# Expert gate and up weights loaded 1792 features wide, their sums in six banks, down products one stretch behind

### What is the reference?

```python
def moe_swiglu(x, router, wg, wu, wd):
    t = x.reshape(bsz * s, d)                       # 256 x 1024
    top_v, top_i = lax.top_k((t @ router).astype(jnp.float32), TOP_K)      # 2 of 8
    top_w = jax.nn.softmax(top_v, axis=-1)
    gate = jnp.sum(jax.nn.one_hot(top_i, N_EXPERTS) * top_w[..., None], axis=1)
    y = jnp.zeros((bsz * s, d), jnp.float32)
    for e in range(N_EXPERTS):                      # wg, wu: 1024 x 3584, wd: 3584 x 1024
        y = y + gate[:, e:e + 1] * swiglu_2(t, wg[e], wu[e], wd[e])
    return y
# swiglu_2(x, wg, wu, wd) = (silu(x @ wg) * (x @ wu)) @ wd
```

### What was edited?

Gate and up are loaded in rows of 1792 features (7168 B), 256 input features at a time. An expert is now two long stretches (`st`) of 14 tiles, and each is made in two rounds (`r`) of 512 input features: gate 0, gate 1, up 0, up 1. The gate sums of the 14 tiles lie in banks 0 to 2, the up sums in banks 3 to 5, and they stay there over both rounds. ScalarE and VectorE work once per long stretch, and the down products run in the two rounds of the next long stretch, from a copy that VectorE makes. The half of the gathered columns that a round needs is copied by ScalarE. What follows the last expert's last long stretch is its own load of down rows, in three parts. The first long stretch has no down products. The first load goes to slot 2 of the ring and half of the second with it. Gather, turning and scatter move into the loop, behind conditions on `e`, `st` and `r`.

The diff, cut:

```diff
+LW = 2 * EW
+LT = 2 * ET
+PER_BANK = 6
+BANKS = [(b, PER_BANK * b, min(PER_BANK, LT - PER_BANK * b)) for b in range(3)]
...
-        pieces = [ring_flat[:, j * GU:(j + 1) * GU] for j in range(4)]
-        pieces += [ring_flat[:, 4 * GU:4 * GU + ET_A * D], arena[:, LATE_AT:LATE_AT + ET_B * D]]
+        places = [[ring_flat[:, a:a + LW] for a in pair] for pair in
+                  ((12288, 12288 + LW), (12288 + 2 * LW, 0), (LW, 2 * LW), (6144, 6144 + LW))]
+        pieces = [ring_flat[:, 12288:12288 + 2 * LW], None, ring_flat[:, LW:3 * LW], ring_flat[:, 6144:6144 + 2 * LW],
+                  arena[:, LATE_AT:LATE_AT + ET_A * D], arena[:, LATE_AT + ET_A * D:LATE_AT + ET * D]]
+        last_down = [ring_flat[:, 12288:18432], ring_flat[:, 0:6144], ring_flat[:, 6144:8192]]
...
+        PIECE_SLOTS = [(2,), (0,), (), (1,)]
...
 SyncE:
-                for j, (w, kh) in enumerate(((gate, 0), (up, 0), (gate, 1), (up, 1))):
-                    place(j)
-                    sp.dma_start(pieces[j].rearrange("p (k n) -> p k n", n=EW),
-                                 w.rearrange("(k p) n -> p k n", p=P)[:, 4 * kh:4 * kh + 4, bass.ds(f0, EW)])\
-                      .then_inc(ex_loaded[j], 16)
+                def rows(w, m):
+                    return w[bass.ds(r * 512 + m * 256, 256), st * LW:(st + 1) * LW].rearrange("(k p) n -> p k n", p=P)
+                for j, (w, m) in enumerate(((inp["moe_w_gate_2"][0, e], 0), (inp["moe_w_gate_2"][0, e], 1),
+                                            (inp["moe_w_up_2"][0, e], 0), (inp["moe_w_up_2"][0, e], 1))):
+                    if j == 1:
+                        if not first:
+                            place(j)
+                        sp.dma_start(places[1][0], rows(w, m)[:, 0]).then_inc(ex_loaded[1], 16)
+                        if first:
+                            place(j)
+                        sp.dma_start(places[1][1], rows(w, m)[:, 1]).then_inc(ex_loaded[1], 16)
+                    else:
+                        place(j)
+                        sp.dma_start(pieces[j].rearrange("p (k n) -> p k n", n=LW), rows(w, m)).then_inc(ex_loaded[j], 16)
+                if downs is None:
+                    return
...
             def moe_pass(b):
+                for r in range(2):
+                    expert_round(0, 0, r, first=b == r == 0)
+                for s in range(1, 2 * N_EXP):
+                    before = ((s - 1) // 2, (s - 1) % 2)
...
+                        with sp.Fori(0, 2) as r:
+                            expert_round(s // 2, s % 2, r, downs=(*before, False))
...
+                for h in range(2):
+                    sp.dma_start(last_down[h].rearrange("p (q n) -> p q n", q=3),
+                                 down[LW + h * EW:LW + h * EW + 6 * P, :].rearrange("(q p s) n -> p q (s n)", q=3, s=2))\
+                      .then_inc(last_loaded[h], 16)
...
+                for h in range(2):
+                    a = LW + h * EW + 6 * P
+                    sp.dma_start(last_down[2][:, h * D:(h + 1) * D], down[a:a + P, :]).then_inc(last_loaded[2], 16)
...
 TensorE, the loop:
+                    with pe.Fori(0, N_LONG) as st:
+                        with pe.Fori(0, 2) as r:
+                            pe.wait_ge(xe_ready, t.up("xe_ready"))
+                            with pe.If(r == 0):
+                                pe.wait_ge(gate_read, e * 6 + st * 3 + (read0 + 1))
+                                pe.wait_ge(drained_dve, e * 4 + (d_dve - 4))
+                                clear((0, 1, 2))
+                            with pe.If(st == 1):
+                                with pe.If(r == 1):
+                                    pe.wait_ge(dve_to_pe, e + (d_perm + 1))
+                                    with pe.If(e < N_EXP - 1):
+                                        gather(0, 0, 2, 2 * CAP)
+                                        gather(0, 1, 5, 2 * CAP)
+                            sweep(0, 0, None, None, third=bank_2_read)
+                            sweep(1, 0, 0, gate_full)
+                            with pe.If(r == 0):
+                                pe.wait_ge(up_read, e * 6 + st * 3 + (up0 + 1))
+                                clear((3, 4, 5))
...
+                            sweep(2, 3, 1, None)
+                            sweep(3, 3, 2, up_full, own=True)
+                            with pe.If(e > 0):
+                                with pe.If(st == 1):
+                                    with pe.If(r == 1):
...
+                                        turn_places()
+                                        y_turn()
+                            with pe.If(e * 2 + st > 0):
...
+                                pe.wait_ge(hid_ready, t.up("hid_ready"))
+                                down(4, 0, ET_A, None)
+                            with pe.If(e > 0):
+                                with pe.If(st == 1):
+                                    with pe.If(r == 1):
...
+                                        for i in range(TT):
+                                            for c in range(2):
+                                                scatter_one(i, c)
+                            with pe.If(e * 2 + st > 0):
+                                down(5, ET_A, ET_B, 4, half_down).then_inc(ex_released[5], 1)
...
 VectorE:
+                def multiply(s):
...
+                def pass_on(s, h):
+                    if 2 * s + h > 0:
+                        dve.wait_ge(ex_released[5], 30 * b + 2 * s + h)
...
+                    dve.tensor_copy(hid_cur, hid_all[:, h * ET * CAP:(h + 1) * ET * CAP]).then_inc(hid_ready, 1)
```

More of the change, by code:

```diff
@@ L476, in build @@
         ex_released = [sem(f"expert_piece_released{i}") for i in range(N_PIECES)]
-        EX_LOADS = [16] * (N_PIECES - 1) + [32]
+        EX_LOADS = [16, 32, 16, 16, 16, 32]
+        last_loaded = [sem(f"last_down_rows_loaded{i}") for i in range(3)]
+        LAST_LOADS = [16, 16, 32]
+        xe_ready = sem("expert_columns_ready")
+        gate_read = sem("expert_gate_sums_read")
+        gather_read = sem("expert_gather_read")
+        up_read = sem("expert_up_sums_read")
         places_used = sem("expert_places_used")
@@ L595, in _, with expert_round @@
             hybrid(1)
[L596 to L603, removed]
+            def expert_round(e, st, r, first=False, downs=None):
                 def place(j):
-                    if first:
-                        place_free(j)
-                    else:
-                        sp.wait_ge(ex_released[j], t.up(f"ex_released{j}"))
-                for j, (w, kh) in enumerate(((gate, 0), (up, 0), (gate, 1), (up, 1))):
-                    place(j)
-                    sp.dma_start(pieces[j].rearrange("p (k n) -> p k n", n=EW),
-                                 w.rearrange("(k p) n -> p k n", p=P)[:, 4 * kh:4 * kh + 4, bass.ds(f0, EW)])\
-                      .then_inc(ex_loaded[j], 16)
[L615 to L619, removed]
@@ new lines, in place @@
+                    if not first:
+                        sp.wait_ge(ex_released[j], t.up(f"ex_released{j}"))
+                    else:
+                        for slot in PIECE_SLOTS[j]:
+                            sp.wait_ge(released[slot], t.count[f"released{slot}"] + 1)
+                def rows(w, m):
[3 more added lines that the diff above has]
+                    if j == 1:
+                        if not first:
+                            place(j)
[6 more added lines that the diff above has]
+                        sp.dma_start(pieces[j].rearrange("p (k n) -> p k n", n=LW), rows(w, m)).then_inc(ex_loaded[j], 16)
@@ new lines, in expert_round @@
+                if downs is None:
+                    return
+                e, st = downs[:2]
+                down, f0 = inp["moe_w_down_2"][0, e], r * EW + st * LW
+                for j in (4, 5):
+                    if downs[2]:
+                        sp.wait_ge(z_ready, 8 * TT)
+                    else:
+                        place(j)
+                    if j == 4:
+                        sp.dma_start(pieces[4].rearrange("p (q n) -> p q n", q=2),
+                                     down[bass.ds(f0, ET_A * P), :].rearrange("(q p s) n -> p q (s n)", q=2, s=2))\
+                          .then_inc(ex_loaded[4], 16)
@@ L624, in moe_pass @@
             def moe_pass(b):
[L625 to L634, removed]
+                for r in range(2):
+                    expert_round(0, 0, r, first=b == r == 0)
+                for s in range(1, 2 * N_EXP):
+                    before = ((s - 1) // 2, (s - 1) % 2)
+                    if s == 1:
+                        for r in range(2):
+                            expert_round(0, 1, r, downs=(*before, b == r == 0))
+                    else:
+                        with sp.Fori(0, 2) as r:
+                            t.enter(r, 2, {f"ex_released{j}": 1 for j in range(N_PIECES)})
+                            expert_round(s // 2, s % 2, r, downs=(*before, False))
```

(215 more changed lines are left out.)

168 lines of the change are left out of this document (58 added, 110 removed).

### What did one profiled run look like?

The page is one execution under the profiler, slowest core; times in us unless marked ns, Lnnn a source line. Parts: engine busy times, 40 slices in busy tenths (PEclk is TensorE's granted clock), DMA queues, the critical chain, the costliest instruction groups (busy, mean ns, idle before and its releaser), DMA issues.

```text
span 2645.7 us, 84148 instructions
## 1 busy us (share of the span) xinstructions
PE 2572.1 (97%) x39456; PEld 2088.7 (79%) x39456; DVE 1211.8 (46%) x1963; ACT 358.0 (14%) x757; POOL 22.5 (1%) x36
## 2 busy tenths in 40 slices
PE   8999999999999999999999999999999999999997
PEld 5789667698599466895667965669989899899996
DVE  3678865488588534786368764550000000000011
ACT  2210114100000012100251001520100101000000
POOL 2000000000000000000000000000000000000000
PEclk9999999999999999999999999999999999999999
DMA  7345422655455523555334543359999999999996
GB/s 214 128 146 175 144 99 94 215 162 176 146 177 166 192 96 127 169 169 190 127 128 144 182 170 133 137 187 394 411 410 411 410 410 411 410 411 410 412 410 264
DMA packets 269838, 619.56 MB, mean 234 GB/s; under 512 B 12471, under 2 KB 128445, under 8 KB 257245
## 3 DMA queue, kind: packets, MB, share of 16 engines
q1 hardware_dynamic: 266480, 606.20, 62.0%
q0 software_dynamic: 2656, 10.10, 1.3%
q10 hardware_dynamic: 524, 0.63, 0.1%
HBM read 615.83 MB, written 1.05 MB: 233 GB/s over the span
## 4 chain that ended last, share of the span: by engine, by line
PE 84%; DMA 12%; DVE 2%; SPq 1%; issue 1%; ACT 0%; DVEq 0%
PE ps L1257 25%; PE ps L2027 11%; PE ps L1314 10%; DMA ring<-in_moe_w_down 8%; PE ps L1147 8%; PE ps L2042 7%; PE ps L1158 5%; DMA ring<-in_moe_w_up 3%; PE ps L1350 3%; PE ps L1451 2%; PE ps L1933 1%; SPq L612 1%; PE ps L1901 1%; PE ps L1746 1%; PE ps L2009 1%; PE ps L1988 1%
## 5 line engine op out<-in xcount | busy, mean ns | idle before, releaser
L2027 PE MATMUL ps<-arena,ring 128*64 128x80 f32 x14336 | 513.8, 233 | 22.5 <-DMA ring<-in_moe_w_up 12.1
L2027 PEld LDWEIGHTS ps<-arena,ring 128*64 128x64 f32 x14336 | 502.6, 139 | 31.6 <-issue 14.1
L3087 DVE TENSOR_TENSOR arena<-arena,ps 128x320 f32<-128x320 f32 x64 | 28.6, 446 | 686.5 <-PE ps L2027 686.5
L1257 PE MATMUL ps<-arena 128*64 128x128 f32 x3520 | 211.6, 273 | 0.0
L1147 PE MATMUL ps<-xT,ring 128*128 128x256 f32 (+1 forms) x928 | 205.7, 381 | 1.3 <-DVE arena L2480 0.9
L1257 PE MATMUL ps<-xT,ring 128*64 128x128 f32 x3520 | 202.6, 273 | 0.0
L1257 PE MATMUL ps<-arena,ring 128*64 128x128 f32 x3520 | 201.9, 273 | 0.0
L1147 PEld LDWEIGHTS ps<-xT,ring 128*128 128x128 f32 (+1 forms) x928 | 174.1, 189 | 31.1 <-issue 6.0
L1257 PEld LDWEIGHTS ps<-arena 128*64 128x64 f32 x3520 | 196.7, 137 | 0.0
L1257 PEld LDWEIGHTS ps<-xT,ring 128*64 128x64 f32 x3520 | 193.9, 137 | 3.1 <-issue 2.8
L1257 PEld LDWEIGHTS ps<-arena,ring 128*64 128x64 f32 x3520 | 194.4, 137 | 0.0
(11 more groups left out here) (515 smaller groups left out, 2823.6 us busy)
## 6 DMA issues: line engine op xcount, KB each, us to landing
ring<-in_moe_w_gate SPq DMA_DIRECT2D x64, 1792.0 KB, 20.1
ring<-in_moe_w_up SPq DMA_DIRECT2D x64, 1792.0 KB, 20.8
ring<-in_moe_w_down SPq DMA_DIRECT2D x32, 2048.0 KB, 21.3
ring<-in_ffn_w_gate_up SPq DMA_DIRECT2D x44, 1024.0 KB, 5.3
ring<-in_ffn_w_gate_up SPq DMA_DIRECT2D x88, 512.0 KB, 7.1
arena<-in_moe_w_down SPq DMA_DIRECT2D x32, 1024.0 KB, 17.7
ring<-in_ffn_w_down SPq DMA_DIRECT2D x55, 512.0 KB, 6.3
ring<-in_ffn_w_down SPq DMA_DIRECT2D x25, 1024.0 KB, 5.0
```

Of the source, the lines that this page charges most:

```text
L1257: ins = pe.matmul(o[h], lhsT=w_of[:, u, k, h], rhs=x_of[:, k, :], start=(k == 0), stop=(k == 3))
L2027: ins = pe.matmul(ps[h, bank, c0:c0 + CAP], lhsT=w_f[:, k, h], rhs=xe[:, 4 * kh + k, :], start=(kh == k == c0 == 0), stop=(kh == 1 and k = ...
L3087: dve.tensor_tensor(hid_e[:, c0 * CAP:(c0 + n) * CAP], silu_e[:, c0 * CAP:(c0 + n) * CAP], ps[:, bank, 0:n * CAP], ALU.mult).then_inc(hid_ ...
```

### What were the times without the change?

| | us |
|---|---|
| median of 3 runs | 2643.86 (2641.73 to 2644.90) |
| profiled execution, its own time | 2647.58 |
| profiled execution, span | 2645.7 |
| TensorE matmul busy | 2572.1 (97%) |
| VectorE busy | 1211.8 (46%) |
| ScalarE busy | 358.0 (14%) |
| first expert load issued | 1750.84 |
| first gate sweep starts | 1775.47 |
| HBM read | 615.83 MB, mean 233 GB/s over the span |

### Faster or slower?

The kernel now needs 0.86% more time.

The changed kernel takes 2668.35 us (median of 4 runs, 2664.03 to 2669.97) against 2644.38 us for the kernel before in the same runs: the ratio is 1.0086, 95% interval 1.0074 to 1.0099. It is slower by 24 us, outside the predicted range of 2612 to 2641 us. The profiled execution is the fastest of the four: 2664.03 us, span 2662.2 us.

What follows compares the result with a forecast made beforehand. The prediction took the experts' weight loads as the bound: the last byte 14.5 us earlier through rate and start, plus 5.5 us less work behind it, made 20 us less, 2624 us, range 2612 to 2641.

Steps and rivals of the forecast that it cites:

- The rate: Gate and up loads: rows of 7168 B run at about 419.5 GB/s, 560 us instead of 577, 17 us less.
- TensorE's share: Experts' loop: a stretch costs TensorE 15.5 us of sweeps and 8.0 of down products, against 26.8 us for its loads.
- strongest rival: TensorE's loop: about ten more conditions cost 2.5 us a round, TensorE binds, end near 2664 us; slower overall 0.10.
- The start: First expert loads: only 7.3 MB fit ahead, loads run freely from about 1779 us, 3 us lost to cold start.
- The end: Behind the last byte: down products of two tiles of fourteen, about 2.3 us instead of 8.0, 5.5 us less.

Runs made afterwards that it cites:

- run 11: Not a run label: "run" is a verb here, loads running 11 MB ahead of the first sweep; in the kernel before, 11.1 MB were in by 1782 us.

### Why was the prediction wrong?

The main cause is that TensorE, not the transfers, became the bound of the changed kernel. Its loop took 107.77 us for each expert, in which 100.3 us are matmuls and 7.5 us are pauses, restarts and clearing around the new conditions and loop ends; the transfers would have needed 104.9 us. Leaving one of fourteen tiles out of TensorE's sweeps, with all loads and conditions kept, brought an expert to 104.80 us and the time from 2668 to 2646.5 us. Adding 41 never-true conditions per expert brought it to 116.1 us and the time to 2735.6 us, 0.20 us for each condition. That the pauses already there come from conditions rests on this price and on the trace, which names no other engine and no transfer for them.

- *The rate.* The prediction took 419.5 GB/s for rows of 7168 B from 407 at 3584 B and 421 at mostly 8192 B. This held: 420 GB/s. But it was not on the path. With the loads cut into rows of 3584 B again the transfers ran at 411 GB/s and the kernel took 2669.8 us, the same.
- *TensorE's share.* The step that failed: the prediction carried the old 15.5 us of sweeps and 8.0 us of down products over as a round's whole cost, gave the new conditions no time in its sum, and so kept the transfers as the bound. It put the conditions under its strongest rival, at 24.7 + 2.5 = 27.2 us a round and 2664 us, and gave every slower outcome together one chance in ten. A round took 26.94 us: 25.1 of matmuls (the 24.7 stands in no row) and 1.9 of the rest. The rival named what happened, but its price was lucky. It came from one pause of 2.9 us, and no branch stands in that pause; it lies in straight code, where one packet of code came in. The price of a condition was in the trace of the kernel before: from 1881 to 2619 us 82 of its compare-and-branch instructions took 0.20 to 0.21 us and 33 took 0.06 to 0.08. The rival's total, 4 us from the measured one, is luck as well: it counts all 32 rounds alike, while the first two had no down products and lost about as much to pauses.
- *The start.* The prediction allowed 3 us of transfers lost. While the first round ran, TensorE paused 1.28 and 1.57 us, and 10.02 us behind it, where the program jumps over down products whose code had not been fetched. In that pause the granted clock fell to 0.50, the 1.2 GHz level, and the transfers, with every place full, moved 4 GB/s from 1800 to 1808. At 389 GB/s from 1780 to 1800, 17 to 1810 and 408 to 1830, instead of 420, some 12 us of transfers were lost. The pause belongs to the jumps: the trace records the two compare-and-branch instructions that jump over the down products at 5.21 and 4.18 us there, and at 0.20 us each behind the second round. With the first expert written out straight the pause vanished, and with the four rounds of every expert written out in one loop, where both first rounds still jump, pauses of 8.8 and 7.5 us stood there. One packet of code came in during each of the two long jumps; that the jump waits for it is inferred from this.
- *The end.* The prediction put 2.3 us of matmuls behind the last byte. It was about 17 us (2626.5 to 2643.6), and still 9 us with one tile of fourteen left out, where the transfers were the bound. The last two rounds of down products, 15.9 us, were put off to the very end, and TensorE came to them late. The forecast had looked at which rows arrive last, not at what else TensorE still had to do by then.

The start and the end explain why the run with one tile left out, bound by its transfers at 420 GB/s, only equals the kernel before: 420 instead of 411 GB/s saves 2.3 us an expert, and 18 us over eight, but 14 us of transfers are lost at its start, the loads no longer run 11 MB ahead of the first sweep, and the tail is no shorter. The 22 us from there to 2668 are the steady loop: 3.0 us for each of the seven experts behind the first, and 1 us that is not traced further.

Where the 24 us against the kernel before lie, by the profiled executions: from the first gate sweep to the end of the down products it took 851.0 us before and 872.6 after. The first expert took about the same in both (1775.5 to 1880.9 and 1771.0 to 1875.1), though half of its down products, 15.9 us, were missing from it in the changed kernel: the pauses and the low clock had used them up, and they came back at the end. The other 5.7 us are the experts behind the first, slower by 6.9 us together (107.5 us each against 106.5, without the 15.9), less 1.2 us of the first. So against the kernel before the loop itself costs 6.9 us, and the 22 us above are its cost against a loop bound by transfers at 420 GB/s. The spans differ by only 16.5 us, as the first sweep of the profiled execution, the fastest of its four, began at 1771.0 us; in the profiled executions of the six experiments it began at 1772.5 to 1776.1.

The Trainium skill, "Runtime: NRT & Kernel Launch", section "Instruction fetch mechanics", says that code comes in blocks of 16 KiB, that crossing a block is mostly hidden, that a taken branch to a block that is not held stalls, and that kernels therefore prefer full unrolling. The block size and the stall agree with these runs (packets of 16 KB; jumps of 5.21 and 4.18 us). That the crossing is hidden agrees with the first 1740 us of the changed kernel: 135 packets came in, and no pause of the matmuls without a visible wait was longer than 0.9 us, at transfers of 82 to 212 GB/s. It does not hold beside the experts' loads at some 420 GB/s, where straight code mostly paused 1.0 to 1.9 us at a block. Full unrolling does not pay here: writing out the four rounds of every expert cost 200 us.

The Trainium skill, "Advanced Engine Details and Errata", section "Control Flow Timing", gives a compare-and-branch about 108 ns. By that the 41 added conditions would have cost 4.4 us an expert, an estimate; measured are 8.3 us. The trace records 0.20 to 0.21 us for each of the added ones, which jump, and 0.06 to 0.08 us for a condition that holds.

### What carries over to other kernels?

When transfers bind a loop by a few per cent, price every condition and loop end that a change puts on the engine next in line before crediting a faster transfer: here 0.20 us for each one that jumps, with 71 compare-and-branch instructions in an expert, ate a margin of 4.6 us per expert. Work that is put off by one stretch comes back behind the last byte, so here it would have paid only if the start had got shorter by as much. Writing a loop out is no free way around its conditions once the code no longer stays on the chip: beside saturated loads it cost 200 us here.

### What was not expected of the hardware?

- A loop body of one round ran without fetching its code again: about 1,500 instructions, the 754 matmul records of a round with gather, turning and scatter and as many weight loads, and no packet of code from 1804 to 2600 us. One of four rounds fetched its code in every pass (131 packets from 1875 to 2600 us), at 134.0 instead of 107.8 us an expert.
- A pause of 7 to 10 us stood where TensorE's program jumped over code that had not run yet, some 480 instructions of down products, turning and scatter, beside saturated weight loads; a single such jump took up to 6.88 us, and one that jumps back over the four rounds 7.92 us. A block of code met in sequence mostly cost 1.0 to 1.9 us.
- A condition that is never true, and so jumps, cost TensorE 0.20 us; the trace records 0.06 to 0.08 us for one that holds.
- Gate and up rows of 7168 instead of 3584 B raised saturated loads from 411 to 420 GB/s. With each load cut into two of narrow rows they were back at 411, the rate that the kernel before had with uncut loads of narrow rows.
